# Weight matrices converted to bf16 inside their transfers, issued from GpSimd, without staging buffers

## The chip, the cores and the metric

The kernel runs on all 8 cores of one Trainium2 chip. Each core takes 4 of the 32 sequences and holds its own copy of the weights; no core talks to another. The metric is the device time of the slowest core in microseconds (us), and lower is better.

## What is computed

A transformer-like layer. The input is normalised, projected by one 1024 x 4096 matrix to eight groups, mixed by an attention half and a convolution half, projected back by a 1024 x 1024 matrix, added to the scaled residual and normalised again.

```python
x = layer_norm(x, ln0_g, ln0_b)                      # x: (32, 2048, 1024) float32
proj = einsum('bsd,de->bse', x, w_in)                # w_in: 1024 x 4096 float32
q, k, v, z_a, bg, cg, h, z_c = split(proj, 8)        # 512 columns each
y_att  = chunk_attention(q, k, v, rel_bias) * silu(z_a)      # 64-frame chunks, own + 8 previous
y_conv = bg * (conv_b + conv3(cg * h)) * silu(z_c)           # causal, 3 taps
h = einsum('bse,ed->bsd', concat(y_att, y_conv), w_out)      # w_out: 1024 x 1024
x = layer_norm(ALPHA * x + h, ln_g, ln_b)
```

## The kernel before

Each core has 8192 tokens, cut into 16 blocks of 512 tokens (4 tiles of 128). A block is a list of dense units, each of 8 matmuls of 512 columns (one per 128 rows of the contraction) into one bank. The units are Q, K (4 each), A (the attention gate, 4), V (4), then C, Z, B, H for each of 4 channel groups, and O (8, the output projection). Scores (L436), probabilities times V (L459) and a few transposes (L372) are woven between them at fixed positions. Ahead of block 0 stands a prologue: the transposes of the 4 first tiles (`first_transposes`), then Q, K of block 0, then its A. The O units of block 0 run in block 1. V and A units read four weight units of 128 columns each; Q, K, C, Z, B, H units read one; O units read all eight row groups of `w_out`.

Every engine runs its own program, written out by hand; order between engines is kept by semaphores. The weights arrive as float32: 32 pieces of `w_in` and 8 of `w_out`, each 128 x 1024, 512 KB. The list `STREAM` says for each piece which float32 staging buffer takes it (x slots 4 to 9, the buffers of the four broadcast tables, the second V buffer; 11 in all) and who converts it. SyncE issues the transfers (`stream`, L1648), waiting for a buffer to be emptied where it is used again. ScalarE converts 23 pieces (`cast`, L542) and GpSimd 17 (`cast`, L1423), each a copy of 128 x 1024 from float32 to bf16, placed in their programs between the other work of the prologue and of block 0. `weight(u)` gives the semaphore on which a matmul waits for piece u.

SyncE's queue begins with the four x tiles of block 0, then pieces 0 to 15 of the stream, the x tiles of block 1 (L1659), further pieces, tables (L1663), and transposes of y (`turn_y`, L1679). The first normalisation runs tile by tile: DVE statistics (L909, L914), GpSimd `rstd_first` (L1433, L1437), DVE `nmr` (L921), ScalarE `xhat` (L548), TensorE transposes (L372), then `xn_out` on ScalarE (L554) and DVE (L948), which put xnT in place for the matmuls. 20 small matmuls (`warm`, L364) fill gaps between the transposes. GpSimd also normalises the attention output (`pv_norm`, L1468 and L1480), which releases `turn_y`, and one GpSimd memset (L1553) waits for all casts. `pv_out` (L648) is the ScalarE copy that frees the bank of the probabilities-times-V products.

Of the kernel before, what the change touches and what calls it, by code (L numbers as in the profile page):

```python
# [16 lines left out]
NCOLS = 4096  # L17
# [17 lines left out]
STREAM = [  # L35
# [148 lines left out]
def build(nseq, seqlen):  # L184
# [7 lines left out]
    nc = bass.Bass("TRN2", target_bir_lowering=False, dynamic_dma_scratch_size=512)  # L192
# [84 lines left out]
    a_xn, a_cast, a_etab, a_warm = sem("a_xn"), sem("a_cast"), sem("a_etab"), sem("a_warm")  # L277
# [9 lines left out]
    g_id, g_va, g_r0, g_r0a, g_r1, g_r1a, g_cast, g_etab = (sem("g_id"), sem("g_va"), sem("g_r0"), sem("g_r0a"), sem("g_r1"),  # L287
                                                      sem("g_r1a"), sem("g_cast"), sem("g_etab"))
# [4 lines left out]
    d_w = {k: sem("d_w" + k) for k in stage}  # L293
# [13 lines left out]
    def weight(u):  # L307

        if WENG[u] == "act":
            return a_cast, ACT_CASTS.index(u) + 1  # L310
        return g_cast, POOL_CASTS.index(u) + 1

    def turned(b, kc):

        if kc in TURNED_ACT[b]:
            return a_xn, 3 * b + 1 + TURNED_ACT[b].index(kc)
        return v_xn, 5 * b + 1 + TURNED_DVE[b].index(kc)

# [42 lines left out]
    def tensor_program(e):  # L361
# [27 lines left out]
        def dense(u, bank, kc):  # L389
# [13 lines left out]
            elif k in "VA":  # L403
                c0 = 1024 if k == "V" else 1536
                for w in range(4):
# [3 lines left out]
                                 rhs=w_in_sb[:, kc, c0:c0 + 512], start=kc == 0, stop=kc == 7)  # L409
            else:  # L410
# [3 lines left out]
                i = e.eng.matmul(m[:, :], lhsT=w_in_sb[:, kc, c0:c0 + 128], rhs=xnT[:, s, kc, :],  # L414
# [116 lines left out]
    def scalar_program(e):  # L531
        act = e.eng.activation

        def cast(u):
            src = stage[WBUF[u]]
            e.wait_ge(d_w[WBUF[u]], 16 * WUSE[u])
# [5 lines left out]
            act(out=dst, in_=src, func=AF.Copy).then_inc(a_cast, 1)  # L542
# [131 lines left out]
        def startup():  # L674
# [26 lines left out]
        def first_block():  # L701
# [3 lines left out]
            cast(16)  # L705
# [23 lines left out]
            cast(23)  # L729
# [39 lines left out]
            cast(37)  # L769
# [3 lines left out]
            cast(39)  # L773
# [1067 lines left out]
```

## Time and profile before

| | us |
|---|---|
| median of 3 runs | 1302.53 |
| fastest and slowest of them | 1301.76, 1354.25 |
| the profiled execution, device time | 1302.4 |
| its cores, first to last instruction | 1295.1 to 1300.6 |
| PE busy, page of the profile | 1258.8 (97% of 1299.7) |
| ScalarE busy | 745.9 |
| GpSimd busy | 485.1 |
| DVE busy | 956.0 |

The page gives the busy time of each engine, then busy tenths in 40 slices of the span, the transfers by queue, the chain of work that ended last, and the costliest groups of instructions. PE is TensorE's matmuls and PEld its weight loads; POOL is GpSimd, DVE is VectorE, ACT is ScalarE, SPq is SyncE's queue. A matmul's recorded duration is longer than the step from one to the next, because matmuls overlap. The granted clock is given as a share of the full 2.4 GHz.

### The profile page before, as it was taken

Reading aid. Unit: us, or ns where it says so; the run is one execution under the profiler, and the core shown is the slowest. Engines: PE = TensorE matmul, PEld = TensorE weight load, DVE = VectorE, ACT = ScalarE, POOL = GpSimd, SP = SyncE. Lnnn points to the kernel's source line nnn. Section 1 sums busy time; section 2 is a strip of 40 time slices with the busy share of each in tenths; the row PEclk is TensorE's granted clock in tenths of the full one; section 3 lists DMA queues with packets and bytes.
Section 4 is the critical chain, followed back from the end, with each engine's and each line's share of the span. In section 5 each row is a group of like instructions: output and inputs, shape, how many; then the busy total and the mean of one; then the engine's idle time right before and its main releaser. Section 6 shows DMA issues by size and latency. Waiting matters only on the chain.

```text
span 1299.7 us, 27252 instructions; the slowest of 8 cores (1295.1 to 1300.6 us)
## 1 busy us (share of the span) xinstructions
PE 1258.8 (97%) x8177; PEld 599.6 (46%) x8340; DVE 956.0 (74%) x1662; ACT 745.9 (57%) x1099; POOL 485.1 (37%) x861
## 2 busy tenths in 40 slices
PE   5998999999999999999999999999999999999996
PEld 3444444444444444444444444444444444444443
DVE  2576897877777686776867767777777877768387
ACT  4785565665545565555654546665564555556562
POOL 3335342433323442433423324433333423335143
PEclk9999999999999999999999999999999999999999
DMA  9985223312223312223223223122232222232022
GB/s 286 322 210 134 78 70 86 90 42 74 74 83 89 89 44 74 82 74 90 57 59 86 75 84 91 46 70 81 75 90 74 58 74 86 72 88 58 9 74 74
DMA packets 121486, 116.09 MB, mean 89 GB/s; under 512 B 98944, under 2 KB 98944, under 8 KB 121216
## 3 DMA queue, kind: packets, MB, share of 16 engines
q1 hardware_dynamic: 121344, 114.35, 30.6%
q8 instruction: 71, 1.16, 0.4%
q14 instruction: 71, 0.58, 0.2%
HBM read 57.69 MB, written 33.55 MB: 70 GB/s over the span
## 4 chain that ended last, share of the span: by engine, by line
PE 93%; DMA 2%; issue 2%; DVE 2%; ACT 0%; POOL 0%; SPq 0%; DVEq 0%; ACTq 0%; POOLq 0%
PE mm L414 33%; PE sc L414 15%; PE mm L408 13%; PE mm L401 12%; PE sc L459 6%; PE sc L436 5%; PE sc L408 4%; PE sc L401 4%; DMA g1bc_sb<-w_out 1%; DMA xs<-x 1%; PE sc L498 1%; DMA yT<-ytok 1%; DVE xs L932 0%; PE sc L372 0%; DVE acc L1017 0%
## 5 line engine op out<-in xcount | busy, mean ns | idle before, releaser
L414 PE MATMUL mm<-xnT,w_in_sb 128*128 128x512 bf16 x2019 | 496.3, 380 | 6.1 <-issue 2.8
L635 ACT ACTIVATE PT<-sc 128x1024 bf16<-128x1024 f32 (+1 forms) x288 | 271.1, 1002 | 116.0 <-PE sc L436 114.0
L414 PEld LDWEIGHTS mm<-xnT,w_in_sb 128*128 128x128 bf16 x2088 | 196.8, 98 | 206.2 <-issue 23.7
L414 PE MATMUL sc<-xnT,w_in_sb 128*128 128x512 bf16 x955 | 237.1, 379 | 1.7 <-ACT PT L635 0.6
L459 PE MATMUL sc<-vA,PT 128*128 128x65 bf16 x2240 | 195.9, 194 | 4.2 <-ACT pvs L648 0.7
L459 PEld LDWEIGHTS sc<-vA,PT 128*128 128x128 bf16 x2240 | 149.4, 97 | 109.2 <-issue 1.5
L1468 POOL TENSOR_TENSOR pvs<-pvs,rden 128x256 f32<-128x256 f32 x128 | 117.9, 921 | 197.1 <-DVE rden L980 196.2
L408 PE MATMUL mm<-w_in_sb,xnT 128*128 128x512 bf16 x740 | 179.7, 380 | 1.8 <-issue 1.1
L401 PE MATMUL mm<-w_out_sb,yT 128*128 128x512 bf16 x696 | 169.3, 380 | 1.1 <-issue 0.6
L975 DVE TENSOR_TENSOR PT<-PT,etab 128x512 bf16<-128x512 bf16 (+1 forms) x304 | 113.5, 393 | 69.7 <-ACT PT L635 69.1
L414 PEld LDWEIGHTS sc<-xnT,w_in_sb 128*128 128x128 bf16 x984 | 93.1, 98 | 95.1 <-issue 1.4
L1480 POOL TENSOR_TENSOR ytok<-pvs,gate 128x256 bf16<-128x256 f32 x128 | 123.8, 967 | 29.0 <-POOL pvs L1468 19.3
L1458 POOL MEMSET PT<- 64x128 bf16 x192 | 33.4, 197 | 241.6 <-ACT PT L635 241.6
L1017 DVE SCALAR_TENSOR_TENSOR acc<-ubuf,cst_sb,acc 128x512 f32<-128x512 f32 x128 | 100.7, 786 | 25.1 <-ACT acc L622 20.2
L408 PEld LDWEIGHTS mm<-w_in_sb,xnT 128*128 128x128 bf16 x768 | 70.7, 98 | 78.9 <-issue 8.3
L1038 DVE SCALAR_TENSOR_TENSOR xs<-xs,mm 128x512 f32<-128x512 f32 x90 | 61.7, 686 | 58.1 <-PE mm L401 52.1
L401 PEld LDWEIGHTS mm<-w_out_sb,yT 128*128 128x128 bf16 x720 | 68.1, 98 | 75.6 <-issue 7.6
L1059 DVE SCALAR_TENSOR_TENSOR xs<-xs,rstd,b1bc_sb 128x1024 f32<-128x1024 f32 x60 | 85.4, 1423 | 10.9 <-POOL rstd L1445 10.8
L942 DVE SCALAR_TENSOR_TENSOR xs<-xs,rstd,ab 128x1024 f32<-128x1024 f32 x64 | 90.1, 1423 | 0.5 <-DVE xs L932 0.2
L909 DVE BATCH_NORM_STATS2 stats<-xs 128x6 f32<-128x512 f32 x128 | 81.8, 681 | 6.8 <-DMA xs<-x 6.8
L658 ACT ACTIVATE xhb<-xs 128x1024 bf16<-128x1024 f32 x56 | 59.2, 1057 | 47.5 <-DVE xs L942 47.5
L622 ACT ACTIVATE acc<-ubuf,cst_sb 128x512 f32<-128x512 f32 x64 | 51.9, 811 | 58.7 <-DVE ubuf L1009 58.7
(111 smaller groups left out, 1449.0 us busy)
## 6 DMA issues: line engine op xcount, KB each, us to landing
xs<-x SPq DMA_DIRECT2D x64, 512.0 KB, 4.8
out<-xs SPq DMA_DIRECT2D x62, 512.0 KB, 3.0
xs<-w_in SPq DMA_DIRECT2D x14, 512.0 KB, 11.1
g1bc_sb<-w_in SPq DMA_DIRECT2D x6, 512.0 KB, 7.8
b1bc_sb<-w_in SPq DMA_DIRECT2D x5, 512.0 KB, 9.1
vA<-w_in SPq DMA_DIRECT2D x5, 512.0 KB, 10.0
yT<-ytok SPq DMA_TRANSPOSE x128, 2.3
yT<-rtab SPq DMA_DIRECT2D x1, 1024.0 KB, 14.0
```

Source lines behind the costliest of these rows:

```text
L401: i = e.eng.matmul(m[:, :], lhsT=yT[:, kc, t * 128:(t + 1) * 128], rhs=w_out_sb[:, kc, hf * 512:(hf + 1) * 512], start=kc == 0, stop=kc == 7)
L408: i = e.eng.matmul(m[:, :], lhsT=xnT[:, s, kc, n * 128:(n + 1) * 128], rhs=w_in_sb[:, kc, c0:c0 + 512], start=kc == 0, stop=kc == 7)
L414: i = e.eng.matmul(m[:, :], lhsT=w_in_sb[:, kc, c0:c0 + 128], rhs=xnT[:, s, kc, :], start=kc == 0, stop=kc == 7)
L459: i = e.eng.matmul(pv[:, t % 2, hh, 0:65], lhsT=PT[:, s, hh, a0:a0 + 128], rhs=vA[:, ks, j % 4, 2 * p + hh, 0:65], start=j == js[0], stop= ...
L635: act(out=PT[:, f % NSC, :, 0:w], in_=sc[x][:, :, 0:w], func=AF.Exp, scale=0.125).then_inc(a_exp, 1)
L909: v.bn_stats(out=stats0[:, u, k, :], in_=xs[:, s, k * 512:(k + 1) * 512]).then_inc(v_st, 1)
L942: v.scalar_tensor_tensor(out=xs[:, s, :], in0=xs[:, s, :], scalar=rstd0[:, u:u + 1], in1=ab0[:], op0=ALU.mult, op1=ALU.add).then_inc(v_rb, 1)
L975: v.tensor_tensor(out=PT[:, s, :, a0:a0 + n], in0=PT[:, s, :, a0:a0 + n], in1=etab[:, 2 * p:2 * p + 2, c0:c0 + n], op=ALU.mult).then_inc(v ...
L1017: v.scalar_tensor_tensor(out=acc[:], in0=ubuf[:, cc % 2, k:k + NTB], scalar=cwh[:, 4 * k + cc:4 * k + cc + 1], in1=acc[:], op0=ALU.mult, o ...
L1059: v.scalar_tensor_tensor(out=xs[:, s, :], in0=xs[:, s, :], scalar=rstd1[:, t:t + 1], in1=b1bc[:], op0=ALU.mult, op1=ALU.add).then_inc(v_ob, 1)
L1468: g.tensor_tensor(out=pvs[:, :, :, 0:64], in0=pvs[:, :, :, 0:64], in1=rden[:, :, :].unsqueeze(3).to_broadcast([128, 2, 2, 64]), op=ALU.mul ...
L1480: g.tensor_tensor(out=ytok[:, 2 * tp:2 * tp + 2, pc:pc + 128].rearrange("p t (h d) -> p t h d", d=64), in0=pvs[:, :, :, 0:64], in1=gate[:, ...
```

## The change

`STREAM`, the staging buffers and all 40 `cast` calls go. The bf16 weights are laid out as [128, 32 pieces, 8, 128], so that each piece is contiguous in a partition, and each piece is brought by one transfer issued from GpSimd's queue whose source is float32 and whose destination is bf16. The order of the pieces is the list `WEIGHTS`; the issues are spread over GpSimd's program. SyncE keeps x, tables, transposes and stores, and waits for pieces 13, 16 and 22 of the list ahead of the x tiles of block 1, of one table and of two others. Tile 3 of x comes in two halves. `warm` runs 42 times ahead of the first transposes and 22, 20, 18, 14 times behind them, and the eight evictions of the first transposes are split 4 and 4. The V and A units read four pieces through a three-dimensional access pattern. The scratch space for descriptors grows from 512 to 1024.

```diff
-STREAM = [
-    ("xs4", 0, "pool"), ("xs5", 2, "pool"), ("xs6", 1, "pool"), ("xs7", 3, "pool"), ("xs8", 4, "act"),
...
-ACT_CASTS = [4, 6, 7, 13, 15, 9, 11, 16, 23, 24, 25, 26, 27, 28, 29, 30, 31, 33, 32, 34, 35, 37, 39]
-POOL_CASTS = [0, 2, 1, 3, 5, 12, 14, 8, 10, 17, 18, 19, 20, 21, 22, 36, 38]
+WEIGHTS = [0, 2, 1, 3, 4, 6, 5, 7, 12, 13, 14, 15, 8, 9, 10, 11] + list(range(16, 40))
+WARM_FIRST = 42
+WARM_AFTER = [22, 20, 18, 14]
-TURNED_ACT = [(0, 4, 5), (0, 2, 4, 6)]
-TURNED_DVE = [(1, 2, 3, 6, 7), (1, 3, 5, 7)]
+TURNED_ACT = [(1, 3, 5, 7), (0, 2, 4, 6)]
+TURNED_DVE = [(0, 2, 4, 6), (1, 3, 5, 7)]
-    nc = bass.Bass("TRN2", target_bir_lowering=False, dynamic_dma_scratch_size=512)
+    nc = bass.Bass("TRN2", target_bir_lowering=False, dynamic_dma_scratch_size=1024)
-    w_in_sb = sb("w_in_sb", [128, 8, NCOLS], BF16)
+    w_in_sb = sb("w_in_sb", [128, 32, 8, 128], BF16)
...
         def first_transposes():
             e.wait_ge(g_set, 2)
+            e.wait_ge(v_ag, 1)
+            warm(WARM_FIRST)
             for t in range(TPB):
                 turn(0, t)
-                warm({1: 12, 2: 8}.get(t, 0))
+                warm(WARM_AFTER[t])
...
-                                 rhs=w_in_sb[:, kc, c0:c0 + 512], start=kc == 0, stop=kc == 7)
+                                 rhs=w_in_sb[:, c0 // 128:c0 // 128 + 4, kc, :], start=kc == 0, stop=kc == 7)
...
-            if u < 32:
-                src = src.rearrange("p (a c) -> p a c", c=128)
-                dst = w_in_sb[:, :, u * 128:(u + 1) * 128]
-            else:
-                dst = w_out_sb[:, u - 32, :]
-            g.tensor_copy(out=dst, in_=src).then_inc(g_cast, 1)
+        def weight_in(n):
+            u = WEIGHTS[n]
+            if u < 32:
+                g.dma_start(out=w_in_sb[:, u, :, :], in_=w_in_d[u].rearrange("p (a c) -> p a c", c=128)).then_inc(d_w[u], 16)
+            else:
+                g.dma_start(out=w_out_sb[:, u - 32, :], in_=w_out_d[(u - 32) * 128:(u - 31) * 128, :]).then_inc(d_w[u], 16)
...
-            for t in range(TPB):
-                rstd_first(0, t)
-            for u in (0, 2, 1, 3, 5, 12, 14, 8, 10):
-                cast(u)
+            rstd_first(0, 0)
+            rstd_first(0, 1)
+            weight_in(0)
+            rstd_first(0, 2)
+            weight_in(1)
+            rstd_first(0, 3)
+            for n in range(2, 16):
+                weight_in(n)
...
+            rstd_first(1, 0)
+            weight_in(16)
+            weight_in(17)
+            rstd_first(1, 1)
+            weight_in(18)
+            rstd_first(1, 2)
+            weight_in(19)
             rstd_first(1, 3)
...
+            weight_in(38)
+            weight_in(39)
             g.memset(vA[:, 1, :, :, 64:65], 2.0).then_inc(g_va, 1)
             pv_norm(0, 3, 0)
...
-            for t in range(TPB):
+            for t in range(TPB - 1):
                 load(0, t)
-            stream(0)
-            stream(1)
+            q.dma_start(out=xs[:, 3, 0:512], in_=x_d[3][:, 0:512]).then_inc(d_x3h, 16)
+            q.dma_start(out=xs[:, 3, 512:1024], in_=x_d[3][:, 512:1024]).then_inc(d_x[3], 16)
             table(cst[:], cst_d, "cst")
-            for k in range(2, 16):
-                stream(k)
+            e.wait_ge(*weight(WEIGHTS[13]))
             for t in range(TPB):
                 load(1, t)
```

## Rows read from the trace of the kernel before

**Rows 1.** The page: its head, busy us by engine, PE in 40 slices.
```profile
span 1299.7 us, 27252 instructions; the slowest of 8 cores (1295.1 to 1300.6 us)
...
PE 1258.8 (97%) x8177; PEld 599.6 (46%) x8340; DVE 956.0 (74%) x1662; ACT 745.9 (57%) x1099; POOL 485.1 (37%) x861
...
PE   5998999999999999999999999999999999999996
```

**Rows 2.** Timeline of PE, core 6: start, us, engine, line, operation; wait in brackets.
```profile
10.79 0.37 PE L372 MATMUL mm<-ident,xhb 128*128 128x128 bf16 x2 [10.79 <-ACT xhb L548]
18.66 3.87 PE L414 MATMUL mm<-xnT,w_in_sb 128*128 128x512 bf16 x16 [1.07 <-ACT xnT L554]
33.23 1.89 PE L408 MATMUL sc<-w_in_sb,xnT 128*128 128x512 bf16 x8 [0.35 <-ACT w_in_sb L542]
73.36 1.89 PE L414 MATMUL sc<-xnT,w_in_sb 128*128 128x512 bf16 x8 [0.58 <-ACT PT L635]
106.37 0.33 PE L459 MATMUL sc<-vA,PT 128*128 128x65 bf16 x3 [3.59 <-ACT pvs L648]
115.88 1.89 PE L401 MATMUL sc<-w_out_sb,yT 128*128 128x512 bf16 x8
```

**Rows 3.** Windows of core 6: busy us of each engine, granted clock, transfer share, GB/s.
```profile
core 6: us, PE busy (x) PEld busy (x) DVE busy (x) ACT busy (x) POOL busy (x), PEclk, DMA share, GB/s
20.00:30.00 10.00, 10.00 (x47) 4.64 (x48) 0.47 (x3) 6.87 (x10) 2.46 (x3) 1.00 1.00 319
30.00:40.00 10.00, 9.65 (x46) 4.23 (x45) 1.38 (x2) 6.30 (x10) 3.12 (x3) 1.00 1.01 321
60.00:110.00 50.00, 45.49 (x281) 20.92 (x280) 36.20 (x60) 39.91 (x61) 19.59 (x29) 0.95 0.81 214
100.00:120.00 20.00, 16.41 (x85) 6.90 (x82) 12.10 (x19) 10.57 (x15) 9.82 (x16) 0.83 0.44 135
```

**Rows 4.** Timeline of ScalarE, core 6: the last-but-one cast and what follows it.
```profile
103.71 1.06 ACT L542 ACTIVATE w_out_sb<-b1bc_sb 128x1024 bf16<-128x1024 f32 x1 [6.22 <-DMA b1bc_sb<-w_out]
105.85 0.37 ACT L648 ACTIVATE pvs<-sc 128x260 f32<-128x260 f32 x1
```

**Rows 5.** Timeline of PE past 90 us: the wait on core 0, then three on core 2.
```profile
106.87 0.25 PE L459 MATMUL sc<-vA,PT 128*128 128x65 bf16 x3 [2.91 <-ACT pvs L648]
...
96.26 0.72 PE L436 MATMUL sc<-qT,kT 64*128 64x512 bf16 x8 [1.32 <-ACT pvs L648]
105.19 0.25 PE L459 MATMUL sc<-vA,PT 128*128 128x65 bf16 x3 [0.72 <-ACT pvs L648]
115.20 1.51 PE L401 MATMUL sc<-w_out_sb,yT 128*128 128x512 bf16 x6 [2.73 <-DMA yT<-ytok]
```

**Rows 6.** Spans and mean granted clock of three cores.
```profile
core 0: 1299.9 us, clock 0.997
...
core 2: 1299.7 us, clock 0.998
...
core 6: 1300.6 us, clock 0.996
```

**Rows 7.** Window 100 to 120 us of core 0, same columns as rows 3.
```profile
100.00:120.00 20.00, 17.09 (x92) 7.43 (x91) 13.99 (x24) 10.45 (x15) 11.42 (x19) 0.91 0.57 166
```

**Rows 8.** Windows with only the casts of GpSimd, then only those of ScalarE.
```profile
0.00:130.00 130.00, 18.05 (x17) 0.97 0.81 235
...
0.00:130.00 130.00, 23.84 (x23) 0.97 0.81 235
```

**Rows 9.** Timeline of GpSimd, core 6, in the front.
```profile
9.78 0.56 POOL L1437 TENSOR_TENSOR rstd<-rstd,nhalf 128x1 f32<-128x1 f32 x1
12.33 0.57 POOL L1437 TENSOR_TENSOR rstd<-rstd,nhalf 128x1 f32<-128x1 f32 x1
13.55 0.22 POOL L1433 TENSOR_SCALAR rstd<-mv 128x1 f32<-128x1 f32 x1 [0.66 <-DVE mv L914]
42.96 0.57 POOL L1437 TENSOR_TENSOR rstd<-rstd,nhalf 128x1 f32<-128x1 f32 x1
45.15 0.22 POOL L1433 TENSOR_SCALAR rstd<-mv 128x1 f32<-128x1 f32 x1 [1.62 <-DVE mv L914]
71.59 1.54 POOL L1468 TENSOR_TENSOR pvs<-pvs,rden 128x256 f32<-128x256 f32 x1 [0.77 <-DVE rden L980]
78.07 0.61 POOL L1468 TENSOR_TENSOR pvs<-pvs,rden 128x256 f32<-128x256 f32 x1 [3.95 <-DVE rden L980]
107.48 0.72 POOL L1468 TENSOR_TENSOR pvs<-pvs,rden 128x256 f32<-128x256 f32 x1
```

**Rows 10.** Transfer issues of `stream` on SyncE by destination: ns min/median/max.
```profile
L1648 SPq DMA_DIRECT2D xs<-w_in x14: 327/476/738, 2.9 to 71.0; - x14
```

**Rows 11.** Window 665 to 676 us of core 6: transposing transfers alone.
```profile
665.00:676.00 11.00, 11.00 (x59) 4.93 (x56) 8.40 (x13) 4.67 (x7) 4.50 (x8) 1.00 0.24 49
```

More of the change, by code:

```diff
@@ L292, in build @@
     d_st = [sem("d_st%d" % s) for s in range(NSLOT)]
-    d_w = {k: sem("d_w" + k) for k in stage}
+    d_x3h = sem("d_x3h")
+    d_w = [sem("d_w%d" % u) for u in range(40)]
     d_tab = {k: sem("d_" + k) for k in ("cst", "rtab", "ag0", "ab0", "g1", "b1")}
@@ L307, in weight @@
     def weight(u):
[L309 to L311 removed]
+        return d_w[u], 16
     def turned(b, kc):
         if kc in TURNED_ACT[b]:
[L316 to L317 removed]
+            return a_xn, 4 * b + 1 + TURNED_ACT[b].index(kc)
+        return v_xn, 4 * b + 1 + TURNED_DVE[b].index(kc)
     def xhat_out(b, t):
@@ L368, in turn @@
             if b == 1:
-                e.wait_ge(a_xn, 3)
-                e.wait_ge(v_xn, 5)
+                e.wait_ge(a_xn, 4)
+                e.wait_ge(v_xn, 4)
             for kc in range(8):
@@ L413, in dense @@
                 x_ready(b, kc, None)
-                i = e.eng.matmul(m[:, :], lhsT=w_in_sb[:, kc, c0:c0 + 128], rhs=xnT[:, s, kc, :],
+                i = e.eng.matmul(m[:, :], lhsT=w_in_sb[:, c0 // 128, kc, :], rhs=xnT[:, s, kc, :],
                                  start=kc == 0, stop=kc == 7)
@@ L422, in scores @@
             if b == 0 and p == 0:
-                e.wait_ge(a_xn, 7)
-                e.wait_ge(v_xn, 9)
+                e.wait_ge(a_xn, 8)
+                e.wait_ge(v_xn, 8)
             for k, x in fills:
@@ L704, in first_block @@
             xhat(1, 0)
-            cast(16)
             xhat(1, 1)
@@ L728, in first_block @@
             za_tanh(1, 0)
-            cast(23)
             make_etab(4)
@@ L734, in first_block @@
             make_etab(7)
-            cast(24)
             pv_out(0, 0, 1)
-            cast(25)
             exp(0, 1, 0)
@@ L768, in first_block @@
             exps(0, 3)
-            cast(37)
             q_out(1, 0)
@@ L772, in first_block @@
             pv_out(0, 3, 0)
-            cast(39)
             q_out(1, 1)
@@ L907, in stats @@
             s, u = slot(b, t), 4 * (b % 2) + t
-            e.wait_ge(d_x[s], 16 * use(b, t))
+            if (b, t, k) == (0, 3, 0):
+                e.wait_ge(d_x3h, 16)
+            else:
+                e.wait_ge(d_x[s], 16 * use(b, t))
             v.bn_stats(out=stats0[:, u, k, :], in_=xs[:, s, k * 512:(k + 1) * 512]).then_inc(v_st, 1)
@@ L1512, in startup @@
             e.wait_ge(g_set, 1)
-            for t in range(TPB):
-                rstd_first(0, t)
-            for u in (0, 2, 1, 3, 5, 12, 14, 8, 10):
-                cast(u)
-        def first_block():
-            for t in range(3):
-                rstd_first(1, t)
-            cast(17)
+            rstd_first(0, 0)
[6 more added lines that the diff above has]
+                weight_in(n)
+        def first_block():
+            rstd_first(1, 0)
[5 more added lines that the diff above has]
+            weight_in(19)
             rstd_first(1, 3)
-            cast(18)
-            cast(19)
+            weight_in(20)
+            weight_in(21)
+            weight_in(22)
             e.wait_ge(a_etab, 2)
-            e.wait_ge(*weight(19))
             g.memset(etab[64:128, 0:2, 0:64], 0.0).then_inc(g_etab, 1)
             e.wait_ge(g_etab, 1)
-            cast(20)
-            cast(21)
-            cast(22)
+            weight_in(23)
+            weight_in(24)
             keep_halo(0, 0)
             pv_norm(0, 0, 0)
+            weight_in(25)
+            weight_in(26)
             e.wait_ge(a_etab, H)
@@ L1539, in first_block @@
             pv_norm(0, 0, 1)
+            weight_in(27)
+            weight_in(28)
             pv_norm(0, 1, 0)
+            weight_in(29)
+            weight_in(30)
             keep_halo(0, 1)
@@ L1543, in first_block @@
             pv_norm(0, 1, 1)
+            weight_in(31)
+            weight_in(32)
             keep_halo(0, 2)
             pv_norm(0, 2, 0)
-            cast(36)
+            weight_in(33)
+            weight_in(34)
+            weight_in(35)
             pv_norm(0, 2, 1)
+            weight_in(36)
+            weight_in(37)
             rstd_first(2, 0)
             keep_halo(0, 3)
-            cast(38)
-            e.wait_ge(g_cast, len(POOL_CASTS))
-            e.wait_ge(a_cast, len(ACT_CASTS))
+            weight_in(38)
+            weight_in(39)
             g.memset(vA[:, 1, :, :, 64:65], 2.0).then_inc(g_va, 1)
@@ L1687, in startup @@
         def startup():
-            for t in range(TPB):
+            for t in range(TPB - 1):
                 load(0, t)
-            stream(0)
-            stream(1)
+            q.dma_start(out=xs[:, 3, 0:512], in_=x_d[3][:, 0:512]).then_inc(d_x3h, 16)
+            q.dma_start(out=xs[:, 3, 512:1024], in_=x_d[3][:, 512:1024]).then_inc(d_x[3], 16)
             table(cst[:], cst_d, "cst")
-            for k in range(2, 16):
-                stream(k)
+            e.wait_ge(*weight(WEIGHTS[13]))
             for t in range(TPB):
                 load(1, t)
-            for k in range(16, 20):
-                stream(k)
+            e.wait_ge(*weight(WEIGHTS[16]))
             table(rtab_sb, rtab_d, "rtab")
-            table(ag0[:], g0bc_d, "ag0", "ag")
-            table(ab0[:], b0bc_d, "ab0", "ab")
-            for k in range(20, 34):
-                stream(k)
-            turn_y(0, 0, 0)
-            turn_y(0, 0, 1)
-            stream(34)
-            stream(35)
-            turn_y(0, 0, 2)
-            turn_y(0, 0, 3)
-            stream(36)
+            e.wait_ge(*weight(WEIGHTS[22]))
+            table(ag0[:], g0bc_d, "ag0")
+            table(ab0[:], b0bc_d, "ab0")
+            for t in range(TPB):
+                turn_y(0, 0, t)
             load(2, 0)
             load(2, 1)
-            stream(37)
-            stream(38)
-            stream(39)
-            table(g1bc[:], g1bc_d, "g1", "g1")
-            table(b1bc[:], b1bc_d, "b1", "b1")
             for t in range(TPB):
                 turn_y(0, 1, t)
+            table(g1bc[:], g1bc_d, "g1")
+            table(b1bc[:], b1bc_d, "b1")
         def steady_block(b):
```

55 lines of the change are left out of this document (4 added, 51 removed), and 9 rows, old and new, of the table STREAM.

## Prediction, made before the changed kernel ran

> **What bounds the kernel now.** I read the page first: PE is busy for 97% of the span and shows a gap only in its first slice [rows 1], so the kernel is bound by TensorE, and the change can give back only what PE loses. Next the timeline of PE, to find those losses: on core 6 the first transpose comes at 10.79 and the first dense matmul at 18.66; behind it there are four waits of note, and from 106.37 on PE has none over 0.5 us up to the tail [rows 2]. The largest is 3.59 us, put down to the ScalarE copy of pvs. The timeline of ScalarE says what was late: the copy stands behind a cast that sat 6.22 us for its transfer [rows 4]. The windows show what followed: from 100 to 120 us the mean granted clock is 0.83 [rows 3]. That is a third of the stretch at 1.2 GHz, and costs (1 - 0.83) x 20 = 3.4 us beside the wait. The other cores lose the same things in other sizes: core 0 waits 2.91 us [rows 5] and has a clock of 0.91 there [rows 7], 1.8 us; core 2 waits 1.32, 0.72 and 2.73 us [rows 5]. All of them end within 1 us of each other [rows 6], so the slowest core after the change is not core 6 by right. The last view is the front by windows: from 20 to 40 us the transfer engines are busy all the time at 320 GB/s while PE is busy 19.65 of 20 us [rows 3]. The front is balanced between PE and the transfers, with very little to spare. This is the place where the change can lose.
>
> **Rate of the new transfers.** A piece of 512 KB (524,288 bytes) at 320 GB/s takes 1.64 us; PE takes 8 matmuls, 1.73 us, for the unit that reads it: the dense matmuls run from 18.66 to 33.23 with 64 of them for Q and K, and the A wait of 0.35 apart that is 14.2 us, 0.22 us each. The source is float32 as before, so as many bytes are read; only the written half shrinks. The trace has no converting transfer. The low bound is 1.6 us a piece, the plain rate [rows 3] (writing half the bytes could gain, but the read side is what was full, so nothing below). The high bound comes from the only transfers that do more than copy, the transposing ones: 24% of 16 engines for 49 GB/s [rows 11] is 78 engine-us per MB, against 16/0.32 = 50 for plain ones, a factor of 1.57 and so 2.5 us a piece. I take 1.64, since a converting transfer has long contiguous rows like the plain one, and a transposing one has not.
>
> **Issue cost.** GpSimd now issues all 40. SyncE's issue takes 0.33 to 0.74 us [rows 10]; a GpSimd instruction over the same tile, the removed cast, takes 18.05/17 = 1.06 us [rows 8]. I take 1.06 and keep 0.33 and 2.0 (the cast next to a contended port stretches as L1468 does, 0.61 against 1.54 us [rows 9], about twice) as ends. GpSimd gains 17 casts of 1.06, loses 40 issues: 42.4 - 18.05 = +24 us over 110 us. From 60 to 110 it is busy 19.6 of 50 us [rows 3], so this is covered there: 15 of the issues (25 to 39) fall in it, 16 us. ScalarE sheds 23 casts, 23.84 us [rows 8], all in the first 107 us; it sits in no steady block, so nothing changes there.
>
> **The front, step by step (core 6).** The first issue stands behind `rstd_first(0, 1)`, which ends at 9.78 + 0.56 = 10.34 [rows 9]; the second behind the next one, at 12.90, done at 13.96. From there piece n lands at about 13.9 + 1.64n: the twelfth (n = 11) at 31.9, the sixteenth at 38.5. A units need the twelfth at 32.9, V units the sixteenth at about 39.8 (33.23 + 4 x 1.73 less the wait). Margins are 1.0 and 1.3 us, so the wait of 0.35 us for a cast [rows 2] goes. `rstd_first(0, 3)` started at 13.55 [rows 9] and now stands behind the second issue, 0.4 us late; the 4/4 split of the evictions and the two halves of tile 3 give about that back. Ends: -1 and +1.5 us on the first dense matmul; I take 0. The extra `warm` matmuls sit where PE idles 10.79 us and between transposes. The x tiles of block 1 are issued at piece 14's landing, some 35 us, and land from 37 to 45; their statistics began at 40.8 in the trace, so this is hidden, barely. Behind each of the three next `rstd_first` stand one or two issues: 2.1 us ahead of the second one (45.15 before [rows 9]), and piece 16 itself is issued only at 42.96 + 0.57 = 43.5 and lands at about 43.5 + 1.06 + 1.64 = 46.2, or later beside the x tiles. PE wants it at about 48. I put +1.0 us here for late x tiles and piece 16; ends 0 and +3.
>
> The Trainium skill, DMA: Bandwidth & Descriptors, Anatomy of one DMA, puts a transfer issued from GpSimd at about 2.0 us plus its bytes at 436 GB/s; by that the piece would land about 3.2 us behind its issue, an estimate from the page, at 46.7 to 47.8, and the sum would not change.
>
> **Block 0.** The 0.58 us wait for an exp behind casts [rows 2] goes, and so do the 3.59 us and the 3.4 us of the slow clock. The memset that waited for all casts waits no more. What is late next? The y transposes ahead of the first O unit, whose GpSimd work is now behind issues 38 and 39: core 2 waited 2.73 us for them [rows 5], core 6 at 115.88 did not [rows 2], since its stall had given them time. I charge 1.5 us (ends 0.5 and 2.7).
>
> **Sum.** Core 6: 1300.6 - 0.35 - 0.58 - 3.59 - 3.4 + 1.0 + 1.5 = 1295.2. Core 0: 1299.9 - 0.6 - 2.91 - 1.8 + 2.5 = 1297.1. Core 2: 1299.7 - 0.6 - 1.32 - 0.72 - 1.2 (its 2.73 becomes 1.5) + 1.0 = 1296.9. The slowest is 1297.1, and 1.8 us lie around the span (1302.4 for 1300.6): 1298.9, say 1299.0. The profiled execution and the median, 1302.53, are the same to 0.1 us, so this is the forecast for the median: 0.3% faster. Nothing in the rest of the program changes; the two-level access pattern of V and A I cost at nothing, since the removed layout had the same 512 columns in one matmul, and it would show in 0.22 us becoming more.
>
> **Rivals.**
> Dear conversion (0.15): each converting packet holds its transfer engine longer. For 2.5 us a piece, the twelfth lands at 41.4, 8.5 us late, the sixteenth at 51.4, another 3.1 late. Behind it 24 pieces (60 us), 4 tiles (6.4) and some 10 us of tables end at 128, when O(0, 0) wants the last at about 110.9 + 11.6 = 122.5: 5 us more. 1299 + 16.6 - 2 (waits that overlap) = 1313. It ends on the slower side from 2.0 us a piece on: there the twelfth piece is 3.0 us late and the sixteenth 1.1 more, 4.1 us against a forecast gain of 3.5. For it: the front has no slack [rows 3]. Against: rows of 4 KB, as before.
> Very dear conversion (0.10): by the same working 2.9 us a piece costs 17.6 + 15 us; from there on the kernel is over 2% slower, 1330 and above. No row supports a factor that large.
> GpSimd's queue (0.13): at 2.0 us an issue, the sixteenth piece is issued at 12.9 + 15 x 2 = 43 and lands at 45, 5 us late; `rstd_first(1, 1)` comes 2 us later and `pv_norm(0, 3, 0)`, at 107.48 before [rows 9], behind 15 x 2 us of issues, some 2 us: 1299 + 9 = 1308. For it: GpSimd operations stretch from 0.61 to 1.54 us [rows 9] while DVE works. Against: from 20 to 40 us, when the rate matters, DVE is busy 1.85 of 20 us [rows 3].
> The Trainium skill, SBUF - State Buffer, SBUF: two separate sides, says that descriptors of a GpSimd transfer are not written while DVE holds the shared port, and that such a transfer looks blocked. The stretched L1468 agrees that the two engines collide; the page would give this rival its price.
> The stall only moves (0.04): the y transposes take what the cast gave back and the clock falls again, 1302.
> The forecast itself holds the remaining 0.58; its own range is 1294 to 1303.
>
> **How the numbers follow.** Over 2% (26 us, about what a measurement of this kernel can tell from no change) faster is impossible but for an error of mine: PE loses only 1299.7 - 1258.8 = 41 us in all [rows 1], most of it ahead of the first transpose and behind the last matmul: 0.01. Slower by over 2% is the very dear conversion plus a little of the other two: 0.11. Same: 0.88. The range: from 1293 (start 1 us earlier, 0.5 us for the y transposes, less 0.03 outside) to 1316, which takes in the dear conversion at its bound and the queue; 0.15 lies above.
>
> **What would show it.** Right: no ACT or POOL casts; a transfer share of 1.0 with about 320 GB/s from 15 to 38 us; first dense matmul at 18 to 19 us; no wait of PE over 1 us before 100; no wait for pvs at 103; granted clock 1.00 from 100 to 120; a wait of 0.5 to 3 us for yT at about 110. Wrong: waits of PE L414 or L408 for w_in transfers, with a rate under 290 GB/s at full share (conversion is dear) or with transfer engines idle between pieces (issue is dear); xhat of block 1 waiting for rstd; a clock under 1.00 in the front.

## The result and the profile after

The changed kernel takes 1318.18 us (median of 4 runs, 1317.53 to 1319.3), against 1302.62 us for the kernel before in the same comparison: ratio 1.0119, 95% interval 1.0107 to 1.0131. It is 1.2% slower. Some executions of every kernel here run slower on part of the cores, and all ratios, and the times of the experiments, leave them out. The forecast was 1299.0, with a range from 1293 to 1316: wrong in sign, and the time lies above the range.

The page of the kernel after, answering to [rows 1]:

```profile
span 1316.0 us, 27502 instructions; the slowest of 8 cores (1308.9 to 1316.0 us)
...
PE 1279.3 (97%) x8436; PEld 605.1 (46%) x8436; DVE 952.2 (72%) x1661; ACT 726.5 (55%) x1077; POOL 490.1 (37%) x884
...
PE   7778999999999999999999999999999999999997
...
PEclk9889999999999999999999999999999999999999
...
q0 software_dynamic: 5760, 10.49, 5.5%
...
w_in_sb<-w_in POOLq DMA_DIRECT2D x32, 256.0 KB, 8.6
...
w_out_sb<-w_out POOLq DMA_DIRECT2D x8, 256.0 KB, 10.5
```

The loss is in the first four slices, 130 us: PE shows 7778 where it had 5998, and the clock, 9889, is below nine tenths in the second and third, where it was 9 throughout. The first slice is busier than before only because of the added `warm` matmuls. The rest of the program is as before, to a tenth. PE's timeline on the slowest core, 3, with its waits (a start, a duration and the wait ahead of it, as in [rows 2]):

```profile
17.43 1.92 PE L398 MATMUL mm<-xnT,w_in_sb 128*128 128x512 bf16 x6
...
36.82 3.57 PE L392 MATMUL sc<-w_in_sb,xnT 128*128 128x512 bf16 x8 [4.72 <-DMA w_in_sb<-w_in]
63.34 4.48 PE L398 MATMUL mm<-xnT,w_in_sb 128*128 128x512 bf16 x20 [3.02 <-DMA w_in_sb<-w_in]
75.94 5.16 PE L398 MATMUL mm<-xnT,w_in_sb 128*128 128x512 bf16 x16 [6.50 <-ACT kT L558]
89.80 1.89 PE L398 MATMUL sc<-xnT,w_in_sb 128*128 128x512 bf16 x8 [0.30 <-ACT PT L609]
130.21 2.66 PE L385 MATMUL sc<-w_out_sb,yT 128*128 128x512 bf16 x6 [4.53 <-DMA yT<-ytok]
```

These are, in order, the A units of the prologue (which want the twelfth piece); the H unit of the first channel group of block 0 (piece 19); the third K unit of block 1, which needs the bank that the first one's copy to kT frees; and the first O unit. A short wait of 0.30 us for an exp lies between them. Over all cores the four waits are 3.1 to 4.7, up to 3.0, 3.9 to 9.0, and 0.8 to 4.5 us. The windows show how the transfers ran and what the clock did; first core 3 after, then core 3 before:

```profile
10.00:16.00 6.00, 6.00 (x100) 5.84 (x99) 2.96 (x9) 4.47 (x4) 5.27 (x11) 1.00 0.66 100
16.00:36.00 20.00, 15.81 (x88) 7.40 (x85) 2.06 (x6) 7.57 (x12) 5.55 (x11) 0.97 1.07 153
...
30.00:40.00 10.00, 5.28 (x18) 1.95 (x17) 0.00 (x0) 1.20 (x2) 0.53 (x1) 0.74 1.06 167
40.00:50.00 10.00, 10.00 (x44) 4.37 (x43) 5.44 (x10) 3.23 (x6) 1.92 (x4) 0.92 0.76 218
...
70.00:80.00 10.00, 4.06 (x12) 1.59 (x13) 3.83 (x6) 7.41 (x13) 1.44 (x4) 0.66 0.60 146
```

```profile
10.00:16.00 6.00, 3.54 (x33) 3.33 (x34) 4.00 (x9) 3.89 (x4) 3.62 (x8) 1.00 0.98 300
16.00:36.00 20.00, 18.47 (x96) 9.25 (x95) 2.51 (x7) 12.85 (x18) 6.93 (x7) 1.00 1.00 332
```

From 10 to 16 us the transfer engines are busy 0.66 of the time where they were busy 0.98. Past 16 us they are full again, with 153 GB/s written; half the source's bytes are written, so this is 306 GB/s read, an estimate of 1.71 us a piece.

**The loss in numbers.** Core 3 took 1297.0 us before and takes 1316.0 now, +19.0. The waits above sum to 19.1; before, those behind its first dense matmul summed to 3.3 (0.40, 0.58, 1.75, 0.57). Behind a long wait matmuls run at the lower of the two clocks: 8 in 3.57 us instead of 1.89 (1.7 us), 0.8 more from 40 to 50 us (clock 0.92), 16 in 5.16 where 16 at the full clock take 3.62 (1.5), 6 in 2.66 against 1.51 in [rows 5] (1.2) and the 16 behind these in 4.14 (0.5): 5.7 us. The first dense matmul starts 1.9 us sooner here (17.43 for 19.34; the mean of the cores 17.95 for 19.05). 19.1 - 3.3 + 5.7 - 1.9 = 19.6, within 0.6 us of it.

What held the pieces back stands in GpSimd's timeline, then in SyncE's and in ScalarE's, core 3:

```profile
10.39 0.78 POOL L1373 DMA_DIRECT2D w_in_sb<-w_in  x1
...
12.44 0.62 POOL L1373 DMA_DIRECT2D w_in_sb<-w_in  x1
...
14.03 3.28 POOL L1373 DMA_DIRECT2D w_in_sb<-w_in  x6
17.65 0.53 POOL L1373 DMA_DIRECT2D w_in_sb<-w_in  x1 [0.34 <-issue]
19.79 0.53 POOL L1373 DMA_DIRECT2D w_in_sb<-w_in  x1 [1.60 <-issue]
23.17 0.53 POOL L1373 DMA_DIRECT2D w_in_sb<-w_in  x1 [2.85 <-issue]
...
47.70 0.22 POOL L1385 TENSOR_SCALAR rstd<-mv 128x1 f32<-128x1 f32 x1 [16.66 <-DVE mv L868]
48.07 0.57 POOL L1389 TENSOR_TENSOR rstd<-rstd,nhalf 128x1 f32<-128x1 f32 x1
48.61 1.16 POOL L1373 DMA_DIRECT2D w_in_sb<-w_in  x2
...
54.75 1.70 POOL L1373 DMA_DIRECT2D w_in_sb<-w_in  x3
```

```profile
39.27 2.36 SPq L1614 DMA_DIRECT2D xs<-x  x4
...
52.91 0.33 SPq L1617 DMA_DIRECT2D yT<-rtab  x1
67.86 0.33 SPq L1617 DMA_DIRECT2D ag<-g0bc  x1
```

```profile
72.51 1.06 ACT L533 ACTIVATE ag<-ag 128x1024 f32<-128x1024 f32 x1 [10.17 <-DMA ag<-g0bc]
```

An issue costs 0.53 to 0.78 us, cheaper than the 1.06 taken. But the first stands behind an rstd, and past the ninth (17.65) the queue takes one only every 1.2 to 3.4 us. Then a chain: the x tiles of block 1 wait for piece 13 and are issued at 39.27; `rstd_first(1, 0)` needs them and comes at 47.70; pieces 16 on stand behind it; piece 16 has landed by 52.91, which releases the 1 MB table `rtab`, and that shares the transfer engines with the pieces behind: piece 19, issued at 53.16, lands at 63.2, where piece 16 took 4.2 us, and its H unit waits. Piece 22 is the last of the three whose issues begin at 54.75; SyncE waits for it and issues table `ag` at 67.86; ScalarE stands 10.17 us for that table, and the copies of K behind it (kT) hold PE for 6.50 us.

### The profile page after: what moved, and what is told of

The parts are those of the page before. It is cut to its first block, busy times and chain, and to the rows that moved or that the text cites. A ratio compares the mean times of both kernels' runs of the same rounds, so it can differ in the third digit from the quotient of the medians.

```text
span 1316.0 us, 27502 instructions; the slowest of 8 cores (1308.9 to 1316.0 us)
## 1 busy us (share of the span) xinstructions
PE 1279.3 (97%) x8436; PEld 605.1 (46%) x8436; DVE 952.2 (72%) x1661; ACT 726.5 (55%) x1077; POOL 490.1 (37%) x884
## 4 chain that ended last, share of the span: by engine, by line
PE 90%; DMA 4%; issue 2%; DVE 2%; POOL 1%; ACT 0%; SPq 0%; DVEq 0%; ACTq 0%; POOLq 0%
PE mm L398 31%; PE sc L398 15%; PE mm L392 12%; PE mm L385 12%; PE sc L420 5%; PE sc L443 5%; PE sc L392 4%; PE sc L385 4%; DMA w_in_sb<-w_in 2%; DMA xs<-x 1%; PE sc L482 1%; POOL w_in_sb L1373 1%; DMA yT<-ytok 1%; DVE stats L863 0%; DMA ag<-g0bc 0%
## 5 line engine op out<-in xcount | busy, mean ns | idle before, releaser
L398 PE MATMUL mm<-xnT,w_in_sb 128*128 128x512 bf16 x2088 | 510.3, 380 | 10.9 <-ACT kT L558 6.5
L398 PE MATMUL sc<-xnT,w_in_sb 128*128 128x512 bf16 x984 | 241.4, 379 | 0.3 <-ACT PT L609 0.3
L392 PE MATMUL mm<-w_in_sb,xnT 128*128 128x512 bf16 x768 | 184.5, 380 | 0.0
L385 PE MATMUL mm<-w_out_sb,yT 128*128 128x512 bf16 x720 | 173.9, 380 | 0.0
L886 DVE SCALAR_TENSOR_TENSOR xs<-xs,mv,ag 128x1024 f32<-128x1024 f32 x64 | 81.9, 1280 | 7.0 <-ACT ag L533 7.0
```

The source lines that it names most:

```text
L385: i = e.eng.matmul(m[:, :], lhsT=yT[:, kc, t * 128:(t + 1) * 128], rhs=w_out_sb[:, kc, hf * 512:(hf + 1) * 512], start=kc == 0, stop=kc == 7)
L392: i = e.eng.matmul(m[:, :], lhsT=xnT[:, s, kc, n * 128:(n + 1) * 128], rhs=w_in_sb[:, c0 // 128:c0 // 128 + 4, kc, :], start=kc == 0, stop ...
L398: i = e.eng.matmul(m[:, :], lhsT=w_in_sb[:, c0 // 128, kc, :], rhs=xnT[:, s, kc, :], start=kc == 0, stop=kc == 7)
```

## The experiments

Each ratio is to the kernel before, measured beside it. The experiments were measured in three groups, on different chips, so ratios and not times are compared between them. Each carries an interval of 0.1 to 0.2% either way.

### m1: the rate of a GpSimd transfer, plain and converting

Sixteen pieces at a time, nothing else: SyncE plain, GpSimd plain, GpSimd converting, twice; then single pieces. It leaves the whole layer out and moves pieces only. It and m2 were executed once each.

```diff
+    for k in range(16):
+        q.dma_start(out=(wb if conv else buf)[:, k, :], in_=w_in_d[...]).then_inc(d_p[i], 16)
```

> Leaves the whole computation out: it only moves pieces. Phases of 16 pieces of 512 KB of float32 on all 8 cores, each phase begun when the last has landed: plain from SyncE, plain from GpSimd, converting to bf16 from GpSimd, the three twice; then single pieces, each awaited, two of each kind. Theory A (conversion holds the transfer engines longer): a converting phase takes at least 5% longer than the plain phase from the same queue, 28 us and more against 26. Theory B (rate as plain, the loss is in start and order): within 2% of it, both 26 to 27 us. If it is the queue and not the conversion, both GpSimd phases are longer than SyncE's.

DVE marks the end of each phase; core 0, the wait is the phase's length (16 pieces by SyncE, 16 by GpSimd, 16 converting, then one of each):

```profile
30.95 0.06 DVE L233 MEMSET mark<- 128x1 f32 x1 [30.95 <-DMA buf<-w_in]
67.17 0.06 DVE L233 MEMSET mark<- 128x1 f32 x1 [36.17 <-DMA buf<-w_in]
101.92 0.06 DVE L233 MEMSET mark<- 128x1 f32 x1 [34.68 <-DMA wb<-w_in]
...
209.83 0.06 DVE L233 MEMSET mark<- 128x1 f32 x1 [3.40 <-DMA buf<-w_in]
214.13 0.06 DVE L233 MEMSET mark<- 128x1 f32 x1 [4.24 <-DMA buf<-w_in]
222.78 0.06 DVE L233 MEMSET mark<- 128x1 f32 x1 [4.21 <-DMA wb<-w_in]
```

GpSimd's issues of the second phase, and a window between two of its batches (columns: DVE, POOL, clock, transfer share, GB/s):

```profile
31.64 3.79 POOL L223 DMA_DIRECT2D buf<-w_in  x7 [30.95 <-DVE mark L233]
47.40 3.65 POOL L223 DMA_DIRECT2D buf<-w_in  x7 [11.97 <-issue]
62.05 1.06 POOL L223 DMA_DIRECT2D buf<-w_in  x2 [10.99 <-issue]
```

```profile
45.00:48.00 3.00, 0.00 (x0) 0.60 (x2) 1.00 0.07 27
```

Conversion costs nothing that shows: 34.7 and 37.6 us for 16 converting pieces, 36.2 and 35.7 for plain ones from the same queue; over all cores 33.2 to 39.7 and 33.2 to 40.3. This ends the dear conversion as a cause. The queue is what differs: SyncE's 16 take 27 to 31 us on core 0, GpSimd's 35 to 38, since seven are issued, then GpSimd stands for 12 us and the transfer engines run empty for some 3 us. One piece alone takes 4.2 us from mark to mark, against 3.4 from SyncE. Most of the difference lies ahead of the issue: GpSimd's comes some 0.6 us behind the mark, and from issue to landing the trace has 3.4 to 3.6 us, against 3.2 to 3.4. By the Trainium skill, DMA: Bandwidth & Descriptors, Anatomy of one DMA, a piece would take 3.2 us, an estimate from the page for a transfer from GpSimd; the 3.4 to 3.6 measured here, with all eight cores running, decides. The Trainium skill, DMA: Bandwidth & Descriptors, SWDGE vs HWDGE vs iDMA, says that GpSimd appends the descriptors to rings in SBUF; the next run changes the space that they are given.

### m2: the same with more descriptor scratch

```diff
-dynamic_dma_scratch_size=1024
+dynamic_dma_scratch_size=4096
```

> The same transfers without computation as m1_rates, with 4096 in place of 1024 for the descriptor scratch. In m1_rates GpSimd issued 7 pieces, stood still until they had landed, and issued 7 more, with the transfer engines idle for some 3 us between; so its phases of 16 took 35 to 38 us, converting or not, against 27 to 29 from SyncE. If the scratch is what stops it, GpSimd now issues all 16 at once and its phases take 27 to 30 us. If GpSimd's queue is slow for another reason, they stay at 35 to 38.

```profile
60.03 0.06 DVE L233 MEMSET mark<- 128x1 f32 x1 [29.76 <-DMA buf<-w_in]
88.96 0.06 DVE L233 MEMSET mark<- 128x1 f32 x1 [28.87 <-DMA wb<-w_in]
...
30.91 8.46 POOL L223 DMA_DIRECT2D buf<-w_in  x16 [30.21 <-DVE mark L233]
```

All 16 issues run through in 8.46 us, and GpSimd's 16 pieces take 28.9 to 31.1 us on core 0, as SyncE's do (30.2 and 28.9 in this run). So the scratch sets how many pieces are in flight: seven at 1024 bytes.

### e1, e2, e3: one repair each in the changed kernel

**e1** takes SyncE's waits ahead of the tables away:

```diff
-            e.wait_ge(*weight(WEIGHTS[16]))
             table(rtab_sb, rtab_d, "rtab")
-            e.wait_ge(*weight(WEIGHTS[22]))
             table(ag0[:], g0bc_d, "ag0")
```

> SyncE no longer waits for pieces 16 and 22 before it issues rtab and the two tables of the first normalisation. Theory B: ScalarE no longer waits 10 us for ag<-g0bc, PE's wait of 6.5 us for kT and the half clock behind it go, 1309 to 1313 us; the wait for a w_in piece near 63 us grows by up to 3 us. Theory A (block 0 is bound by the transfers' rate): the stall moves to a weight, 1316 to 1319.

1312.7 us, ratio 1.0076 (1.0056 to 1.0097). The wait for kT, 5.9 us in the mean of the cores, is gone on every core, so the tables that waited for pieces were its cause (the edit takes both waits away; ScalarE stood for the one behind piece 22). With the half clock behind it some 8 us were in play on core 3, and 5.6 came back in time: the three tables now run ahead of pieces 16 on, and a wait for weights of block 0 at 56 to 59 us is 4.0 to 5.5 us, where the H unit's was up to 3.0.

**e2** issues the first pieces sooner:

```diff
             rstd_first(0, 0)
+            for n in range(3):
+                weight_in(n)
             rstd_first(0, 1)
-            weight_in(0)
+            weight_in(3)
             rstd_first(0, 2)
-            weight_in(1)
             rstd_first(0, 3)
-            for n in range(2, 16):
+            for n in range(4, 16):
```

> GpSimd issues pieces 0 to 2 behind the first rstd instead of one behind the second and one behind the third, so the stream of weights begins some 3 us sooner. Theory B: the A unit's wait for w_in (3 to 5 us on the cores) falls to 1 to 2.5 us, and with it the stretch at half clock; 1312 to 1315. Theory A: the wait comes from 12 pieces at a dear rate, it falls by 1 us at most, 1316 to 1318. If the x tiles suffer, the first dense matmul comes later by what the wait gives back, and the time is the same.

1312.5 us (two executions only), ratio 1.0072 (1.0052 to 1.0093). Core 3, the first piece and the A units:

```profile
7.95 1.84 POOL L1373 DMA_DIRECT2D w_in_sb<-w_in  x3
```

```profile
32.78 1.89 PE L392 MATMUL sc<-w_in_sb,xnT 128*128 128x512 bf16 x8 [0.28 <-DMA w_in_sb<-w_in]
```

Three pieces issued 2 to 5 us sooner (before: 10.39, 12.44, 14.03) take the wait of the A units from 4.72 to 0.28 us (0 to 1.55 on all cores) and 6 us off the time, half clock included. The limit of seven in flight stayed as it was; so the A wait is the late start of the stream, not that limit. The waits for kT remain on all cores, and on six of them those for H.

**e3** issues pieces 16 to 19 ahead of the rstd of block 1:

```diff
-            rstd_first(1, 0)
             weight_in(16)
             weight_in(17)
-            rstd_first(1, 1)
             weight_in(18)
-            rstd_first(1, 2)
             weight_in(19)
+            rstd_first(1, 0)
+            rstd_first(1, 1)
+            rstd_first(1, 2)
             rstd_first(1, 3)
```

> Pieces 16 to 19 are issued right behind piece 15, ahead of the rstd of block 1, not between them. Theory B: they land before 50 us, PE's wait for w_in near 63 us (2 to 3 us on the cores) goes, 1314 to 1316. Theory A: they take from the x tiles of block 1 what they gain, and the wait moves to the transposes near 52 us: 1317 to 1319.

1316.59 us, ratio 1.0106 (1.0088 to 1.0125), not to be told from the changed kernel. The wait at 63 us is gone, but PE now waits at 49 to 53 us for a gate of DVE (0.9 to 4.4 us) and on six cores up to 58 us for xhat of block 1 (0.3 to 1.7 each time). Both wait for the x tiles of block 1, which now land beside these pieces; core 4, PE and then DVE, whose gate stands behind the statistics:

```profile
52.67 3.29 PE L392 MATMUL sc<-w_in_sb,xnT 128*128 128x512 bf16 x8 [4.43 <-DVE gate L943]
...
49.87 1.29 DVE L863 BATCH_NORM_STATS2 stats<-xs 128x6 f32<-128x512 f32 x2 [5.27 <-DMA xs<-x]
```

The wait moved.

### r2: less scratch

```diff
-dynamic_dma_scratch_size=1024
+dynamic_dma_scratch_size=512
```

> The changed kernel with the descriptor scratch back at 512, so that about half as many pieces can be in flight. If the limit on pieces in flight sets the rate in the front, the A unit's wait grows from 3 to 5 us to 8 us and more, and the kernel is slower than the changed one by over 5 us, 1323 and up. If the front is bound by what the memory delivers and by the late start, 3 pieces in flight still cover it and the time stays at 1317 to 1320.

The trace has never more than three pieces issued and not landed, where the changed kernel had seven: ratio 1.0154 (1.0134 to 1.0174), 0.35% above the changed kernel's; the A wait grows to 3.7 to 6.7 us, and on three cores the V units behind it wait 1.3 to 1.7 more. So the limit can hurt, at three.

### c1, c4: all repairs together, with ten and with seven in flight

c1 has e2's and e3's order, x tiles of block 1 behind piece 10, tables `ag0` and `ab0` behind piece 18, 1536 bytes of scratch. c4 is the same with 1024.

```diff
-            e.wait_ge(*weight(WEIGHTS[13]))
+            e.wait_ge(*weight(WEIGHTS[10]))
...
-            e.wait_ge(*weight(WEIGHTS[22]))
+            e.wait_ge(*weight(WEIGHTS[18]))
```

> All order changes at once: pieces 0 to 2 behind the first rstd, pieces 16 to 19 ahead of the rstd of block 1, the x tiles of block 1 released by the landing of piece 10 and not 13, the tables by piece 18 and not 22, scratch 1536. Theory (the loss is start and order): the waits for w_in, for xhat and for kT shrink together to under 4 us in sum, 1301 to 1307 us. Rival (the converting transfers are short of rate in block 0 too): they move, 1311 or more.

> The repaired schedule with the changed kernel's own 1024 bytes of descriptor scratch instead of 1536 (7 pieces in flight instead of 10). If the limit in flight costs what the run with 512 bytes hints at (4 us for 3 instead of 7 in flight), this comes out 1 to 3 us above the repaired schedule: 1304 to 1306, with the wait for pieces 8 to 15 longer by 1 to 2 us. If the order of issues did all of it, 1302.5 to 1303.5.

c1: 1302.0 us, ratio 1.0006 (0.9996 to 1.0016). c4: ratio 1.0007 (0.9996 to 1.0017). With the scratch unchanged the order of issues alone takes the kernel from 1.0119 to 1.0007. Ten in flight in place of seven bought nothing that can be measured; the two intervals leave room for a microsecond or two, so of the 1 to 3 us that I named for c4 the lower end is not excluded. The wait for pieces 12 to 15 near 42 us is 1.4 to 2.2 us in c1 and 2.1 to 3.0 in c4, but that is not the limit either: c3 below, with ten in flight and measured beside c4, has 2.0 to 3.9. c1 on core 3, the only waits from the first dense matmul on:

```profile
41.51 5.30 PE L392 MATMUL mm<-w_in_sb,xnT 128*128 128x512 bf16 x16 [2.15 <-DMA w_in_sb<-w_in]
75.32 1.89 PE L398 MATMUL sc<-xnT,w_in_sb 128*128 128x512 bf16 x8 [0.30 <-ACT PT L609]
113.56 2.02 PE L385 MATMUL sc<-w_out_sb,yT 128*128 128x512 bf16 x6 [2.36 <-DMA yT<-ytok]
```

### h1: the first sixteen pieces staged and cast as before

The staging buffers and casts of pieces 0 to 15 come back; pieces 16 to 39 are converted by their transfers, 16 to 19 ahead of the rstd of block 1, and the tables wait for no piece. The front keeps its warm matmuls.

```diff
-            rstd_first(0, 1)
-            weight_in(0)
...
+            for u in POOL_CASTS:
+                cast(u)
...
+            for k in range(2, 16):
+                stream(k)
```

> The first 16 pieces as in the kernel before (plain transfers from SyncE, staging buffers, 9 casts on GpSimd and 7 on ScalarE), pieces 16 to 39 by converting transfers from GpSimd; the warm matmuls and eviction split of the changed kernel stay. Theory (the front lost by the late start of the weights, block 0 won by the casts that went): no wait of PE above 1 us before 100 us, none for pvs at 103, one of 1 to 3 us for yT: 1296 to 1301 us. Rival (block 0 loses with converting transfers as well): 1305 and more.

1303.7 us, ratio 1.0019 (1.001 to 1.0029), some 3 us over the top of what was expected. No core waits for the A units, so SyncE's stream does keep the front fed. What is left are waits of 0.2 to 1.6 us at the units of the first channel group of block 0, where the expectation had none above 1 us, and 2.0 to 3.0 us for yT:

```profile
53.70 1.02 PE L418 MATMUL sc<-xnT,w_in_sb 128*128 128x512 bf16 x4 [1.19 <-DMA w_in_sb<-w_in]
...
112.92 1.46 PE L405 MATMUL sc<-w_out_sb,yT 128*128 128x512 bf16 x6 [2.39 <-DMA yT<-ytok]
```

### p1: the front alone, on the kernel before

Only the warm matmuls, the two halves of x tile 3 and the 4-4 split; staging and casts as before.

```diff
+            e.wait_ge(v_ag, 1)
+            warm(WARM_FIRST)
             for t in range(TPB):
                 turn(0, t)
-                warm({1: 12, 2: 8}.get(t, 0))
+                warm(WARM_AFTER[t])
```

> The kernel before with the changed kernel's front alone (42 + 22 + 20 + 18 + 14 warm matmuls, the half load of x tile 3, the 4-4 split of the first write-outs), its staging, casts and loads as they were. If the front gives the 1.0 us that was forecast for it, the first dense matmul starts at 17.1 to 17.9 us instead of 18.7, the waits of before behind it stay, and the time is 0.5 to 1.5 us under the kernel before (1301.1 to 1302.1 where that is 1302.6), ratio 0.999. Rival: the first matmuls start sooner but then wait for the first weight casts, so the ratio is 1.000; or the clock is granted longer and more than 2 us come back.

1301.79 us, ratio 0.9988 (0.9978 to 0.9997): the only version here that is measurably faster than the kernel before, by 1.6 us. The first dense matmul comes at 18.49 us in the mean of the cores, against 19.05. The pvs wait stays, but the clock holds on all cores from 100 to 120 us but one (0.91), while two had lost it before ([rows 3, 7]). Where the 1.6 us come from the traces don't show: the A units behind Q and K now wait 0.2 to 1.9 us for a cast, where it was 0.4 at most, and start at 34.0 us in the mean, against 33.5, so the 0.6 us won at the first dense matmul are lost again there, as the rival in the expectation had it. Core 3:

```profile
106.35 0.25 PE L464 MATMUL sc<-vA,PT 128*128 128x65 bf16 x3 [2.58 <-ACT pvs L653]
```

### c3, c2: the last wait, and a still earlier start

c3 is c1 with pieces 38 and 39 and `pv_norm(0, 3, 0)` ahead of `rstd_first(2, 0)`; c2 is c3 with pieces 0 and 1 issued before the first rstd and 2 and 3 right behind it.

```diff
+            weight_in(0)
+            weight_in(1)
             e.wait_ge(g_set, 1)
             rstd_first(0, 0)
```

> The schedule repaired in four places (first run of it: 1302.8), with one move more: pieces 38 and 39, the halo copy and pv_norm(0,3,0) go ahead of rstd(2,0), for which GpSimd stood 2.35 us. If the wait of the out projection for yT (2.4 us at 112 to 125 us, then half clock) comes from that, it falls to under 1 us and the time to 1299 to 1301. Rival: yT's wait is for the transposing transfers themselves or for ScalarE's pvs and stays over 1.5 us, with the time at 1302 to 1304.

> As the run with pieces 38 and 39 moved, and pieces 0 and 1 issued before the first rstd instead of behind it, some 2 us sooner. If the wait for pieces 12 to 15 at 41 us (1.4 to 2.2 us) is for the late start of the stream, it falls below 1 us and the time is 1 to 2 us less than the other run: 1297 to 1300. Rival: those transfers take bandwidth from x tiles 2 and 3, the first dense matmul starts 1 to 2 us later and nothing is won.

c3: ratio 0.9998 (0.9989 to 1.0007). The wait for yT falls to 0.5 to 3.0 us (mean 1.4) from 1.7 to 4.0 where c1 had it; under 1 us on three cores only. The expectation holds in part, and the time doesn't show it. c2: ratio 1.0012 (1.0001 to 1.0023), the rival's outcome: the first dense matmul starts at 21.5 to 23.7 us where c3 has 17.2 to 18.4. The time grows by less than that, 0.14% over c3: on two cores the waits for weights behind it are gone. DVE and PE of core 3 show why; PE's first line is a later tile's transposes waiting:

```profile
13.07 0.69 DVE L863 BATCH_NORM_STATS2 stats<-xs 128x6 f32<-128x512 f32 x1 [1.68 <-DMA xs<-x]
```

```profile
17.70 0.37 PE L354 MATMUL mm<-ident,gate 128*128 128x128 bf16 x2 [3.11 <-ACT gate L522]
...
22.00 4.31 PE L398 MATMUL mm<-xnT,w_in_sb 128*128 128x512 bf16 x16
```

The half tile of x is late; that the pieces issued at 2.11 and 8.32 us share the transfer engines with it is the likely reason, and no run isolates it. Of the three starts tried, the one behind the first rstd (e2, c1) is the best: behind the second and ahead of all are both worse.

## Why the prediction was wrong, point by point

- **Rate of the new transfers: right.** 1.64 us a piece was taken and 1.71 measured past 16 us; m1 and m2 show that conversion adds nothing. The rival of dear conversion, whose 1313 lies nearest to the result, is wrong in its cause.
- **Issue cost: bounded rightly, taken too high**: 0.53 to 0.78 us against 1.06. Issue cost is no term of the loss.
- **"From there piece n lands at about 13.9 + 1.64n: the twelfth at 31.9": the first step that failed, in its start.** The twelfth landed at 36.7 on core 3, and the A units ran at 36.8. The step lets full rate begin at once. In fact piece 2 is issued at 14.03, and the first four pieces land at 14.6, 17.3, 19.5 and 22.9, the fourth 4.0 us behind the formula's 18.8 (2.8 to 5.8 us over all cores). From the fourth to the twelfth the spacing is 1.73 us (1.60 to 1.81 over all cores), about as taken. So the rate was right and the whole delay lies in the start. Part of it is the late issue of pieces 2 and 3; why the fourth takes 8.2 us from issue to landing, where the first took 4.3, I put down to the pieces behind it that share the transfer engines, and no run isolates that. The sum never compared the stretch from 10 to 16 us with the one before, where SyncE kept the engines at 0.98. e2 shows the step's price: about 6 us with its half clock.
- **The chain of x tiles and piece 16: right place, mis-sized.** +1.0 us was charged with ends 0 and +3. Piece 13 landed 4 us later than I had it, all later links shifted (x tiles at 39.27 for 35, piece 16 issued at 48.61 for 43.5), and the H unit waited 3.02 us. It was not piece 16 that was late but piece 19, beside table `rtab`, which the sum left out. e3 shows that moving the pieces alone only turns this into other waits.
- **The tables: missed.** The text of the change names SyncE's wait for piece 22, but no term follows it to ScalarE and kT. It cost 6.50 us and a clock of 0.66 from 70 to 80 us on core 3; e1 removes the wait and gives 5.6 us. A term of the sum put at nothing, it is with the start of the stream the largest miss.
- **The y transposes: right cause, too small.** 1.5 us charged, bounds to 2.7; measured 4.53 on core 3, 0.8 to 4.5 on all, with half clock behind it. c3 shows that rstd(2, 0) ahead of pv_norm is part of it; what the rest is stays open.
- **The gains: right in kind.** The pvs wait and the slow clock from 100 to 120 us are gone (clock 1.00 there); the wait for the cast ahead of the A units too, but the 0.58 us for an exp only fell to 0.30. The 3.4 us taken for the slow clock on core 6 count some of the 3.59 us of waiting twice, since the clock falls before the wait ends (0.81 from 103 to 107 us). The front: 0 taken with -1 as an end, -1.1 measured at the first dense matmul, and p1 gives 0.6 of it there by the front alone. The gain, forecast at 3 to 8 us by core, was smaller than the waits that came.
- **GpSimd's queue as a rival** had the right end (the queue holds the pieces and the rstd) by the wrong mechanism: not the cost of an issue but its place.

The repaired order brings the loss back to nothing (c1, c3), and no more: the waits for casts are gone, and in their place stand waits for pieces 12 to 15 and for yT of about the same size. No version with converting transfers is faster than the kernel before; p1, which keeps the casts, is by 0.12%.

## What to carry to other kernels

When transfers move to another engine's queue, write down when each is issued and what it stands behind, then follow every semaphore that now counts on it to the last reader; here tables that waited for pieces cost 5.6 us (e1), more than the 3.5 us that the whole change was forecast to save. A stream at full rate loses at its start: compare the share of the transfer engines in the first microseconds, before and after, and follow the first pieces one by one. Place first issues between the loads that the front itself needs: three pieces issued 2 to 5 us too late cost 6 us (e2), and two issued some 6 us sooner than that delayed the first dense matmul by 4.5 (c2).

## What the runs showed of the hardware

- A transfer that converts float32 to bf16 runs like a plain one of the same queue: 28.9 to 30.3 us against 29.8 to 31.1 for 16 pieces (core 0, m2).
- The descriptor scratch limits transfers in flight: 3 at 512 bytes (r2), 7 at 1024 (m1, the changed kernel), 10 at 1536 (c1), for 128 x 1024 float32, counted in the traces as pieces issued and not landed. In m1 GpSimd refilled only when all seven had landed (47.0, next issue 47.40), and the transfer engines stood at 0.07 busy for 3 us; in the changed kernel it issued one behind each landing. Why the two differ stays open.
- A GpSimd issue in a row took 0.53 us. A lone 512 KB piece took 3.4 to 3.6 us from issue to landing from GpSimd and 3.2 to 3.4 from SyncE (m1, core 0, all eight cores running).
